# Beginning of a two-block forward pass: x loaded and turned by tile, parameters loaded by two queues and turned after the first product

## What was changed

x is loaded in four tiles of 128 tokens, each with a semaphore of its own, with the first weight chunk between the second and the third and the second chunk behind the fourth, all by SyncE. Each tile is turned when it has landed: eight transposes into two banks, and then ScalarE and VectorE keep the high and low part of half a tile (four channel blocks of 128 tokens) at a time. ScalarE issues the identity and six loads of parameter rows; SyncE issues the other 25 and the tables of ones behind its large loads, and then chunks 2 and 3 and the filter network and tables, that ScalarE issued before. The parameters are turned behind the first product, in bank 5, and stored by VectorE at the start of its Hyena part; ScalarE waits for them before it reads the first product. TensorE enters the Hyena stage without the barrier (`starts=True`); its first product waits for the first half of the last tile, and from channel block 4 on for the second half. The later wait on `x_last` counts 32 instead of 16, as that semaphore is used once before.

```diff
@@ -224,7 +224,7 @@
         chunks_done = sem("chunks_done")
         consts_in = sem("consts_in")
         params_in = sem("params_in")
-        x_in = sem("x_in")
+        x_in, x_last = sem("x_in"), sem("x_last_tile_in")
         dve_link = sem("dve_link")
         act_link = sem("act_link")
         stage_done = {e: sem(f"{e}_stage_done") for e in ("pe", "dve", "act")}
@@ -304,73 +304,108 @@
             return w.rearrange("(k p) c -> p k c", p=P)
 
 
-        def turn_x(e):
-            for ch in range(DT):
+        def half_bank(tt, h):
+
+            return PS[:, 2 * tt + h, :].rearrange("p (c s) -> p c s", c=HT)
+
+        def half_tile(z, tt, h):
+            return z[:, HT * h:HT * (h + 1), tt * P:(tt + 1) * P]
+
+        def turn_x(e, tt):
+            for h in range(2):
+                for ch in range(HT):
+                    last = nc.tensor.transpose(half_bank(tt, h)[:, ch, :], x[:, tt, (HT * h + ch) * P:(HT * h + ch + 1) * P], ident[:, :])
+                last.then_inc(x_turned, 1)
+
+        def turn_x_high(e, tt):
+            for h in range(2):
+                e.wait_ge(x_turned, 2 * tt + h + 1)
+                nc.scalar.activation(half_tile(xhi, tt, h), half_bank(tt, h), ACT.Copy).then_inc(turned_hi, 1)
+
+        def turn_x_low(e, tt):
+            for h in range(2):
+                e.wait_ge(turned_hi, 2 * tt + h + 1)
+                nc.vector.tensor_tensor(half_tile(xlo, tt, h), half_bank(tt, h), half_tile(xhi, tt, h).bitcast(F32),
+                                        ALU.subtract).then_inc(x_kept, 1)
+
+
+        EARLY_ROWS = 6
+
+        def stage_setup():
+            par_step = sem("param_step")
+            ROWS_CLEAR, TURNED, READY = 1, 2, 3
+            per_load = 32 + 16 * sum(P // width for table in (PAR1, PAR2) for _, _, width in table.values())
+            tile_in = [x_in, sem("x_second_tile_in"), sem("x_third_tile_in"), x_last]
+            w = tiles_of(t["w_in"][0])
+            rows = [(which, name, first) for which, table in enumerate((PAR1, PAR2)) for name, (_, _, width) in table.items()
+                    for first in range(0, P, width)]
+
+            def load_row(e, which, name, first):
+                at, n, width = (PAR1, PAR2)[which][name]
+                src = t[name]
+                while len(src.shape) > 1:
+                    names = "abcd"[:len(src.shape)]
+                    src = src.rearrange(f"{' '.join(names)} -> ({' '.join(names)})")
+                e.dma_start(prow[at:at + n, which, first:first + width], src.rearrange("(r w) -> r w", w=width)).then_inc(params_in, 16)
+
+            def load_x(e, tt):
+                e.dma_start(x[:, tt, :], t["x"][0, tt * P:(tt + 1) * P, :]).then_inc(tile_in[tt], 16)
+
+            def sp(e):
+                load_x(e, 0)
+                load_x(e, 1)
+                load_chunk(e, 0, 0, 0, w[:, :, bass.ts(0, P)], kview)
+                load_x(e, 2)
+                load_x(e, 3)
+                load_chunk(e, 0, 0, 1, w[:, :, bass.ts(1, P)], kview)
+                e.wait_ge(par_step, ROWS_CLEAR)
+                for row in rows[EARLY_ROWS:]:
+                    load_row(e, *row)
+                for dst, name in ((ones, "ones"), (half_ones, "half_ones")):
+                    e.dma_start(dst[:, :], c[name]).then_inc(params_in, 16)
+
+            def act(e):
+                e.dma_start(ident[:, :], c["ident"]).then_inc(consts_in, 16)
+                e.wait_ge(par_step, ROWS_CLEAR)
+                for row in rows[:EARLY_ROWS]:
+                    load_row(e, *row)
+                turn_x_high(e, 0)
+                turn_x_high(e, 1)
+                split_high(e, 0, 0, 0)
+                turn_x_high(e, 2)
+                turn_x_high(e, 3)
+                split_high(e, 0, 0, 1)
+
+            def pe(e):
+                e.wait_ge(consts_in, 16)
                 for tt in range(TT):
-                    last = nc.tensor.transpose(PS[:, ch, tt * P:(tt + 1) * P], x[:, tt, ch * P:(ch + 1) * P], ident[:, :])
-                last.then_inc(x_turned, 1)
-
-        def turn_x_high(e, turn):
-            for ch in range(DT):
-                e.wait_ge(x_turned, turn * DT + ch + 1)
-                nc.scalar.activation(xhi[:, ch, :], PS[:, ch, :], ACT.Copy).then_inc(turned_hi, 1)
-
-        def turn_x_low(e, turn):
-            for ch in range(DT):
-                e.wait_ge(turned_hi, turn * DT + ch + 1)
-                nc.vector.tensor_tensor(xlo[:, ch, :], PS[:, ch, :], xhi[:, ch, :].bitcast(F32),
-                                        ALU.subtract).then_inc(x_kept, 1)
-
-
-        def stage_setup():
-            par_turned, par_ready = sem("par_turned"), sem("par_ready")
-            rows_clear = sem("param_rows_clear")
-            per_load = 16 * sum(P // width for table in (PAR1, PAR2) for _, _, width in table.values())
-
-            def sp(e):
-                e.dma_start(x[:, :, :], t["x"][0].rearrange("(t p) d -> p t d", p=P)).then_inc(x_in, 16)
-
-            def act(e):
-                for dst, name in ((ident, "ident"), (ones, "ones"), (half_ones, "half_ones")):
-                    e.dma_start(dst[:, :], c[name]).then_inc(consts_in, 16)
-                e.wait_ge(rows_clear, 1)
-                for which, table in enumerate((PAR1, PAR2)):
-                    for name, (at, rows, width) in table.items():
-                        src = t[name]
-                        while len(src.shape) > 1:
-                            names = "abcd"[:len(src.shape)]
-                            src = src.rearrange(f"{' '.join(names)} -> ({' '.join(names)})")
-                        for first in range(0, P, width):
-                            e.dma_start(prow[at:at + rows, which, first:first + width],
-                                        src.rearrange("(r w) -> r w", w=width)).then_inc(params_in, 16)
-                for j in range(SPLITS):
-                    split_high(e, 0, 0, j)
-                turn_x_high(e, 0)
-
-            def pe(e):
-                e.wait_ge(consts_in, 48)
+                    e.wait_ge(tile_in[tt], 16)
+                    turn_x(e, tt)
+
+            def turn_params(e):
                 e.wait_ge(params_in, per_load)
-                nc.tensor.transpose(PS[:, 7, 0:N1], prow[0:N1, 0, :], ident[0:N1, 0:N1])
-                nc.tensor.transpose(PS[:, 7, P:P + N2], prow[0:N2, 1, :], ident[0:N2, 0:N2]).then_inc(par_turned, 1)
-                e.wait_ge(x_in, 16)
-                e.wait_ge(par_ready, 1)
-                turn_x(e)
+                nc.tensor.transpose(PS[:, 5, 0:N1], prow[0:N1, 0, :], ident[0:N1, 0:N1])
+                nc.tensor.transpose(PS[:, 5, P:P + N2], prow[0:N2, 1, :], ident[0:N2, 0:N2]).then_inc(par_step, 1)
 
             def dve(e):
-                nc.vector.memset(prow[:, :, :], 0.0).then_inc(rows_clear, 1)
-                e.wait_ge(par_turned, 1)
+                nc.vector.memset(prow[:, :, :], 0.0).then_inc(par_step, 1)
+                for tt in range(TT):
+                    turn_x_low(e, tt)
+
+            def keep_params(e):
+                e.wait_ge(par_step, TURNED)
                 mu, nmu, _ = PAR1["rw_mu"]
-                nc.vector.tensor_copy(par[:, 0:mu], PS[:, 7, 0:mu])
-                nc.vector.tensor_copy(par[:, mu + nmu:N1], PS[:, 7, mu + nmu:N1])
-                nc.vector.tensor_scalar(par[:, mu:mu + nmu], PS[:, 7, mu:mu + nmu], -1.0, 1.0, ALU.mult, ALU.add)
-                nc.vector.tensor_scalar(half_mu, PS[:, 7, mu:mu + nmu], 0.5, None, ALU.mult)
-                nc.vector.tensor_copy(par[:, P:P + N2], PS[:, 7, P:P + N2]).then_inc(par_ready, 1)
-                turn_x_low(e, 0)
+                nc.vector.tensor_copy(par[:, 0:mu], PS[:, 5, 0:mu])
+                nc.vector.tensor_copy(par[:, mu + nmu:N1], PS[:, 5, mu + nmu:N1])
+                nc.vector.tensor_scalar(par[:, mu:mu + nmu], PS[:, 5, mu:mu + nmu], -1.0, 1.0, ALU.mult, ALU.add)
+                nc.vector.tensor_scalar(half_mu, PS[:, 5, mu:mu + nmu], 0.5, None, ALU.mult)
+                nc.vector.tensor_copy(par[:, P:P + N2], PS[:, 5, P:P + N2]).then_inc(par_step, 1)
 
             parts.append(dict(sp=sp, act=act, pe=pe, dve=dve))
-
-
-        def stage_hyena():
+            return dict(turn=turn_params, keep=keep_params, ready=(par_step, READY))
+
+
+        def stage_hyena(params):
             a = Area("hyena", end=LATE)
             vh = a(12, SEQ)
             dft = a(2, 2, 2, HALF)
@@ -409,25 +444,32 @@
 
             def sp(e):
                 for i in rolled(e, 3):
-                    for j in range(4):
+                    first = isinstance(i, int)
+                    for j in range(2 if first else 0, 4):
                         load_chunk(e, base, i, j, w[:, :, bass.ts(4 * i + j, P)], kview)
-
-            def spec_no(which, ft, odd):
-                return 4 * which + 2 * ft + odd + 1
-
-            def act(e):
-                s = nc.scalar
+                    if first:
+                        load_tables(e)
+
+            def load_tables(e):
```

(30 more changed lines are left out.)

## The program it belongs to

```python
def short_conv3(z, w, b):
    return w[0] * shift_prev(z) + w[1] * z + w[2] * shift_next(z) + b
...
def reference(x, w_in, hy_conv_w, hy_conv_b, ...):
    x = first_block(x, w_in, hy_conv_w, hy_conv_b, ...)   # begins with x @ w_in, then short_conv3 on its first 1536 columns
    return second_block(x, p_2, positions_2, ...)
```

## Where the time went without the edit

| | before |
|---|---|
| median of 3 runs | 2543.23 us (2542.69 to 2545.43) |
| the profiled execution's own time | 2549.52 us |
| its span in the profile | 2547.7 us |
| granted TensorE clock, mean | 0.985 |
| TensorE matmul busy | 2411.7 us (95%) |
| TensorE weight load busy | 1953.2 us (77%) |
| VectorE / ScalarE / GpSimd busy | 1051.2 / 811.0 / 782.4 us |
| chain that ended last: PE | 83% |

### One profiled run, no edit

One profiled execution on the slowest core, in us unless ns is written; L12 is line 12 of the kernel. 1 busy time (PEld: TensorE's weight loads), 2 busy tenths in 40 slices (PEclk: granted clock), 3 DMA queues, 4 the chain that ended last, 5 costly groups with the idle time before them and its releaser, 6 DMA issues.

```text
span 2547.7 us, 42527 instructions
## 1 busy us (share of the span) xinstructions
PE 2411.7 (95%) x17888; PEld 1953.2 (77%) x17888; DVE 1051.2 (41%) x1634; ACT 811.0 (32%) x1198; POOL 782.4 (31%) x386
## 2 busy tenths in 40 slices
PE   6998988879999999999999999999999989999999
PEld 5656777778878888884578888887888768888887
DVE  3554466653343222054544223042677745222023
ACT  3212434423232222222433222122455523222222
POOL 2122222233443444441024444442000023444443
PEclk9999999999999999999999999999999989999999
DMA  6112200012333333341022333332222122333322
GB/s 179 45 33 69 67 4 4 4 48 73 99 108 92 99 91 115 99 140 40 1 67 86 96 99 98 108 108 86 75 59 67 59 74 70 96 99 99 108 91 91
DMA packets 259275, 200.21 MB, mean 79 GB/s; under 512 B 13702, under 2 KB 239725, under 8 KB 258736
## 3 DMA queue, kind: packets, MB, share of 16 engines
q1 hardware_dynamic: 248272, 183.39, 23.8%
q10 hardware_dynamic: 10848, 14.54, 1.8%
HBM read 195.80 MB, written 2.10 MB: 78 GB/s over the span
## 4 chain that ended last, share of the span: by engine, by line
PE 83%; DVE 9%; ACT 4%; issue 2%; PEld 1%; POOL 1%; ACTq 0%; DMA 0%; DVEq 0%; PEldq 0%
PE psum_banks L292 22%; PE psum_banks L294 22%; PE psum_banks L293 22%; PE psum_banks L2024 2%; PE psum_banks L1040 2%; PE psum_banks L483 1%; PE psum_banks L2583 1%; PE psum_banks L2049 1%; PE psum_banks L1781 1%; PE psum_banks L908 1%; PE psum_banks L2048 1%; DVE rwkv_buffer L1264 1%; PE psum_banks L490 1%; PE psum_banks L1022 1%; PE psum_banks L2064 1%
## 5 line engine op out<-in xcount | busy, mean ns | idle before, releaser
L271 POOL TENSOR_TENSOR weights_lo<-weight_ring,weights_hi 128x1024 fp32r<-128x1024 f32 x262 | 627.5, 2396 | 1356.5 <-ACT weights_hi L260 1314.2
L292 PE MATMUL psum_banks<-x_by_channel_hi,weights_hi 128*128 128x512 f32 (+1 forms) x1696 | 655.8, 387 | 9.9 <-DVE weights_lo L2434 5.9
L294 PE MATMUL psum_banks<-x_by_channel_hi,weights_lo 128*128 128x512 f32 (+1 forms) x1696 | 648.3, 382 | 0.0
L293 PE MATMUL psum_banks<-x_by_channel_lo,weights_hi 128*128 128x512 f32 (+1 forms) x1696 | 648.1, 382 | 0.0
L260 ACT ACTIVATE weights_hi<-weight_ring 128x1024 fp32r<-128x1024 f32 x264 | 279.6, 1059 | 965.1 <-PE psum_banks L294 956.0
L292 PEld LDWEIGHTS psum_banks<-x_by_channel_hi,weights_hi 128*128 128x128 f32 x1696 | 320.0, 189 | 78.1 <-issue 14.7
L294 PEld LDWEIGHTS psum_banks<-x_by_channel_hi,weights_lo 128*128 128x128 f32 x1696 | 319.8, 189 | 62.5
L293 PEld LDWEIGHTS psum_banks<-x_by_channel_lo,weights_hi 128*128 128x128 f32 x1696 | 320.1, 189 | 59.9 <-issue 0.2
L1874 DVE TENSOR_TENSOR hidden_lo<-ffn_buffer,hidden_hi 128x512 f32 (+1 forms) x66 | 122.5, 1857 | 413.6 <-ACT hidden_hi L1837 413.6
L292 PE MATMUL psum_banks<-weights_hi,hidden_hi 128*128 128x512 f32 x480 | 187.2, 390 | 0.8 <-issue 0.8
L1740 DVE SCALAR_TENSOR_TENSOR psum_banks<-x_by_token,psum_banks 128x1024 f32<-128x1024 f32 x24 | 29.4, 1224 | 382.1 <-PE psum_banks L294 382.1
(11 more groups left out here) (423 smaller groups left out, 3563.1 us busy)
## 6 DMA issues: line engine op xcount, KB each, us to landing
weight_ring<-in_ffn_w_in SPq DMA_DIRECT2D x88, 512.0 KB, 3.8
weight_ring<-in_ffn_w_down SPq DMA_DIRECT2D x66, 512.0 KB, 3.5
weight_ring<-in_w_in SPq DMA_DIRECT2D x43, 512.0 KB, 4.0
weight_ring<-in_hgrn_w_in SPq DMA_DIRECT2D x32, 512.0 KB, 4.0
weight_ring<-in_ffn_w_gate SPq DMA_DIRECT2D x22, 512.0 KB, 3.8
weight_ring<-in_ffn_w_up SPq DMA_DIRECT2D x22, 512.0 KB, 3.8
weight_ring<-in_ple_w_gate SPq DMA_DIRECT2D x16, 512.0 KB, 3.4
weight_ring<-in_w_o SPq DMA_DIRECT2D x8, 512.0 KB, 3.6
```

The source lines that it names most:

```text
L271: nc.gpsimd.tensor_tensor(wlo[:, j % SPLITS, :], ring[:, j % SLOTS, :], whi[:, j % SPLITS, :].bitcast(F32), ALU.subtract).then_inc(lo_done, 1)
L292: nc.tensor.matmul(bank, lh, rh, start=first, stop=False)
L293: nc.tensor.matmul(bank, lh, rl, start=False, stop=False)
L294: return nc.tensor.matmul(bank, ll, rh, start=False, stop=last)
```

## Expected

TensorE was taken as the chain from its first product on, about 5.5 us a product. First product 13.0 us earlier, less about 0.6 for parameter transposes, net 12.4: 2530.8 us, 0.49% faster, range 2527.5 to 2535.5.

## On the chip

New time over old: 0.9974, so close to no change.

The changed kernel takes 2536.86 us (2536.15 to 2540.67), the kernel before 2544.86 us in the same comparison: ratio 0.9974, 95% interval 0.9966 to 0.9982. The two medians lie 8.0 us apart; by the ratio, which goes by all executions and not by the middle ones, the change is worth 6.6 us (4.6 to 8.7), about half of the 12.4 that was forecast. Ratios compare fast executions alone, so one of the ten of the kernel before, which took 5242.81 us, does not count. The span of the profiled execution is 2535.0 us against 2547.7.

A forecast was written before the change was run, and what follows sets the result against it.

The forecast's parts named there:

- the 12.4 that was forecast: Whole kernel: net gain in us, first product 13.0 earlier less about 0.6 for the parameters' two transposes.
- That what is saved at the beginning reaches the end: From the first product on TensorE is the chain, about 5.5 us a product, so the start's saving should reach the end.
- First product at about 14.2 us, from the landing of x, four transposes, a copy and a subtraction: Kernel start: x lands at 11.5 us, then 0.7, 0.6, 0.7 and about 0.7 for hand-overs; first product 13.0 us earlier.
- The parameters' two transposes about 0.6 us: Between two products on TensorE: the moved parameter transposes give back about 0.6 us.
- Parameters landed by 18.2 us, just in time: SyncE issues 33 loads by about 13.3 us, landing takes 4.87; needed near 19.7; a few us may return as wait.
- Chunk 4 lands at about 31 us, just before it is wanted at 32, and costs nothing: Weight chunk 4 queued behind 3 MB of tables, which take 12.9 us at 244 GB/s, to about 31; wanted about 32.
- a remote way to lose over 13 us: In-order queue makes TensorE stand after the first product and at chunks 4 to 6: 2550 us; slower over 0.2%, chance 0.03.

## Review

### Why half of the forecast gain came

**The main cause.** The first product began 13.6 us earlier (at 13.54 instead of 27.18), but only 5.7 us of that had reached the end of the twelve first products. Of the other 8.0 one stand of TensorE took 7.7. The change gave SyncE's queue the order parameters, chunks 2 and 3, filter network, 3 MB of tables, and then weight chunk 4. Chunk 4 was issued at 25.49 us and landed at 38.4. With chunks 4 and 5 issued ahead of the tables ScalarE rounded chunk 4 at 31.04 us, in an execution whose first product was 0.7 us earlier, so in the changed kernel it was some 6.7 us late. There ScalarE waited 11.57 us for it, TensorE stood 5.0 us behind ScalarE, and then ran at the 1.2 GHz level until 47.8 us, which cost 2.7 us more (14.8 instead of 12.1 us for the same work). With that order and nothing else changed the stand, the wait and the fall of the clock were gone: the twelve products ended 14.1 us earlier than before (0.7 of that from faster transposes of x in that execution), and the kernel took 2533.27 us, ratio 0.9949 (0.9932 to 0.9966), where the change alone had 0.9974 (0.9966 to 0.9982). At the end of the twelve products that is 8.5 us between the two, by the ratios 6.4: falls of the granted clock further on, in one profiled execution and not in the other, take part of it.

**That what is saved at the beginning reaches the end** held as far as the twelve products wherever nothing stood in between. With chunks 4 and 5 ahead of the tables, loading x in one transfer instead of four tiles moved the first product by 3.7 us and the end of the twelve products by 3.75. With the stand in place the same edit moved the first by 3.1 and the second by only 1.9.

**First product at about 14.2 us, from the landing of x, four transposes, a copy and a subtraction**: right in mechanism and nearly in size, 13.54 measured. Two small errors partly cancelled. The last tile, issued at 2.76 us, landed 7.7 us later, at 10.5 and not 11.5; what stood behind it took 3.1 us and not 2.7, as TensorE was still turning the tile before at 0.23 us a transpose, where the kernel before had 0.16 on average. In the run with chunks 4 and 5 ahead of the tables the last sixteen took 0.14 us each, and the first product began at 12.84.

**The parameters' two transposes about 0.6 us**: too much. They began at 19.14 us and the next product's first matmul at 19.27; the cost is near 0.2 us.

**Parameters landed by 18.2 us, just in time**: right in outcome, TensorE did not wait for them at 19.14, but partly by luck. SyncE had issued its 33 loads by 15.7 us and not by 13.3, and the last of them landed less than 3.9 us after its issue, where 4.87 was taken. How tight it was, the run shows in which ScalarE issued the tables: there the parameters landed among the tables and TensorE stood 5.46 us.

**Chunk 4 lands at about 31 us, just before it is wanted at 32, and costs nothing**: this is the step that failed. It landed at 38.4 us and cost 7.7. The rate was not far off: 3.1 MB of tables and 0.5 MB of chunk from 22.26 us, where SyncE reached the tables, at the 244 GB/s taken from x give 37.3. Two terms were left out of the sum. One is bytes: chunk 4 itself, and chunks 2 and 3 ahead of the tables, 1.6 MB together, 6.4 us at the same rate. The other is SyncE's time: the tables were to begin near 18 us, right behind the parameters, but an issue of parameters took 2.5 us, those of chunks 2 and 3 1.1 and nine small loads 5.4. The run with the nine small loads on ScalarE shows that the second alone does not explain it: the tables were issued 5.1 us earlier, and chunk 4 landed only 1.9 us earlier, at 36.4. Chunks 2 to 4, the tables and the small loads, 4.9 MB on their way from 15.8 us on, at 244 GB/s give 36.0. TensorE would have gone without a stand up to a landing at about 33.4 (an estimate, 38.4 less the stand of 5.0). A slack of 1 us was taken as enough, and a stand entered only as a remote way to lose over 13 us, not as a price of 5 to 8 with a chance of its own; the 2550 us named for it would take 19 us given back, not 13. Nor was the clock behind a stand priced.

**Was it SyncE's issue time, the order, or the traffic?** With the nine small loads on ScalarE, the tables were issued 5 us earlier, the features of the filter network landed 10.77 us after their issue, and TensorE stood 4.19 us for them; chunk 4, landed at 36.4 us, caught it no more only because it was late already. With the tables on ScalarE it stood 5.46 us at the parameters. So in these runs the issue time only chose which load was caught. What costs is that 3 MB wanted at about 60 us are on their way ahead of, or beside, loads wanted within 10 us; a second queue did not help in either run that used it. And it is not the sum of the traffic, for with the same bytes in a better order nothing stood.

The Trainium skill says both halves of this. "DMA: Bandwidth & Descriptors", section "Queues, rings and completion order", has each DMA engine take the descriptors of one ring in order; the trace agrees, with chunk 4 landing 12.9 us after its issue behind the tables, where the median landing of a weight chunk is 4.7 us. Its section "Issuing engines are not separate DMA queues" says that loads issued by different engines run on the same 16 DMA engines and interleave; the run with the small loads on ScalarE agrees, with 10.77 us for 66 KB.

After the stand of 5.0 us the profile shows the granted clock at 0.51 for 5.7 us, and at 1.00 from 47.8 us on, with TensorE busy throughout. "TensorE: Matmul & The Clock Gate" in the Trainium skill, section "Part 1: The HAM clock gate", calls the throttled state the default, released by activity; the trace agrees, with 0.51 behind the stand and 1.00 again once TensorE worked.

### What to carry to other kernels

When loads are moved to another queue, write down for the first tens of microseconds when each is issued, when the bytes ahead of it have gone, and when it is wanted, with every small issue between (most 0.25 to 0.6 us here) and with the bytes of every piece, its own too; a large load that is wanted late belongs behind the next pieces of the stream that feeds the bounding engine (two were enough here). Moving loads to a second queue only changed, in both runs that did it, which load was caught. And price a stand of the bounding engine with the clock that it loses: here 2.7 us on top of 5.0.

### What the runs showed of the hardware that was not expected

- An issue is not always cheap. On SyncE most took 0.25 to 0.6 us, but the first behind 3 MB in six loads took 2.51 us, and with x as one load 3.85 us for the second chunk and 2.94 for the next row of parameters. The changed kernel's chunk 4 behind the tables took 3.35 us to issue. That the issuing engine is held until part of the earlier loads has drained is a guess; no run here tests it.
- The same transposes of x ran at two speeds. In the changed kernel all thirty-two took 0.23 us each; with chunks 4 and 5 ahead of the tables the first sixteen took 3.67 us, 0.23 each, and the last sixteen 0.14 each, which brought the first product 0.7 us forward. It looks like the lower of the two clock levels, but the profile has the granted clock at 1.00 throughout, so its figure for the first microseconds is not to be leaned on, and no run shows what sets the moment of the rise.
